# Adding each expert's weighted rows to the residual rows in memory by accumulating scatters

**Trace summary.** How to read it: one execution, slowest core, us unless ns; L and a number is a source line. 1 busy time by engine, 2 the same in 40 slices (tenths; PEclk the granted TensorE clock), 3 DMA queues, 4 the chain that set the end, 5 groups by cost and what they waited for, 6 DMA issues and landing times.

```text
span 667.3 us, 10785 instructions
## 1 busy us (share of the span) xinstructions
PE 641.3 (96%) x3660; PEld 535.7 (80%) x3660; DVE 449.6 (67%) x630; ACT 423.0 (63%) x822; POOL 99.6 (15%) x146
## 2 busy tenths in 40 slices
PE   8999999999999999989989999999999999999994
PEld 7998897889789876767888788888888888888761
DVE  5433334324443655644577899999999999999956
ACT  6914545554565455542534788888888888888735
POOL 4312322121110000000014111111100011110034
PEclk9999999999999998988989999999999999999998
DMA  9973432101210231008438999999999999999347
GB/s 310 304 239 89 166 133 96 64 1 64 64 51 31 64 111 63 2 4 317 187 127 243 286 399 400 398 398 399 399 397 397 399 400 400 399 399 402 143 131 280
DMA packets 67575, 152.77 MB, mean 229 GB/s; under 512 B 3636, under 2 KB 15964, under 8 KB 67536
## 3 DMA queue, kind: packets, MB, share of 16 engines
q1 hardware_dynamic: 58544, 121.71, 50.6%
q0 software_dynamic: 8976, 30.54, 12.6%
q10 hardware_dynamic: 16, 0.00, 0.0%
HBM read 135.96 MB, written 17.62 MB: 230 GB/s over the span
## 4 chain that ended last, share of the span: by engine, by line
PE 89%; DVE 5%; ACT 3%; issue 1%; DMA 0%; DVEq 0%; ACTq 0%
PE S L1617 13%; PE S L1619 13%; PE S L1618 13%; PE PJ L1617 10%; PE PJ L1618 9%; PE PJ L1619 9%; PE PO L1790 4%; PE S L1753 3%; PE PO L1791 3%; PE PJ L1909 2%; PE S L2039 2%; PE TX L1776 2%; PE S L1678 1%; DVE w_lo L1198 1%; PE TX L1916 1%
## 5 line engine op out<-in xcount | busy, mean ns | idle before, releaser
L1617 PE MATMUL S<-w_hi,act_hi 128*128 128x512 f32 x384 | 152.4, 397 | 3.2 <-DVE act_lo L1501 1.1
L1619 PE MATMUL S<-w_hi,act_lo 128*128 128x512 f32 x384 | 149.8, 390 | 0.0
L1618 PE MATMUL S<-w_lo,act_hi 128*128 128x512 f32 x384 | 149.5, 389 | 0.0
L1523 DVE TENSOR_TENSOR w_lo<-raw,w_hi 128x1024 fp32r<-128x1024 f32 x90 | 108.7, 1223 | 7.4 <-ACT w_hi L1112 3.0
L1112 ACT ACTIVATE w_hi<-raw 128x1024 fp32r<-128x1024 f32 x90 | 95.4, 1060 | 19.0 <-PE S L1619 19.0
L1617 PEld LDWEIGHTS S<-w_hi,act_hi 128*128 128x128 f32 x384 | 72.1, 188 | 18.1 <-issue 2.0
L1619 PEld LDWEIGHTS S<-w_hi,act_lo 128*128 128x128 f32 x384 | 72.1, 188 | 15.2
L1618 PEld LDWEIGHTS S<-w_lo,act_hi 128*128 128x128 f32 x384 | 72.2, 188 | 14.0
L1617 PE MATMUL PJ<-w_hi,act_hi 128*128 128x256 f32 (+1 forms) x224 | 76.6, 342 | 2.6 <-DVE h L1310 1.4
L1266 DVE TENSOR_TENSOR_SCAN attn_buf<-attn_buf 128x144 f32<-128x144 f32 (+3 forms) x32 | 27.4, 858 | 67.3 <-ACT attn_buf L991 67.3
L1618 PE MATMUL PJ<-w_lo,act_hi 128*128 128x256 f32 (+1 forms) x224 | 71.5, 319 | 0.0
(11 more groups left out here) (254 smaller groups left out, 1118.6 us busy)
## 6 DMA issues: line engine op xcount, KB each, us to landing
raw<-in_w_down_dram SPq DMA_DIRECT2D x31, 1024.0 KB, 14.2
attn_buf<-in_w_gate_dram SPq DMA_DIRECT2D x16, 1024.0 KB, 14.6
raw<-in_w_in_dram SPq DMA_DIRECT2D x11, 1024.0 KB, 11.8
raw<-in_w_gate_dram SPq DMA_DIRECT2D x9, 1024.0 KB, 12.4
raw<-in_w_up_dram SPq DMA_DIRECT2D x9, 1024.0 KB, 12.7
attn_buf<-in_w_up_dram SPq DMA_DIRECT2D x8, 1024.0 KB, 14.2
v_buf<-in_w_up_dram SPq DMA_DIRECT2D x8, 1024.0 KB, 13.9
slot_rows<-rows POOLq DMA_DIRECT2D x15, 512.0 KB, 7.0
```

What stands on the lines that cost most here:

```text
L1523: dve.tensor_tensor(w_lo[:, b, :], raw_half(m, half), w_hi[:, b, :].bitcast(F32), ALU.subtract).then_inc(piece_lo, 1)
L1617: pe.matmul(dst, lh, rh, start=start, stop=False)
L1618: pe.matmul(dst, lh, rl, start=False, stop=False)
L1619: return pe.matmul(dst, ll, rh, start=False, stop=stop)
```

**Starting point.**

| | before |
|---|---|
| time, median of 3 runs | 666.18 us (663.92 to 667.07) |
| the profiled execution, its own time | 668.92 us |
| its span | 667.3 us |
| TensorE busy | 641.3 us (96%) |
| VectorE, ScalarE, GpSimd busy | 449.6, 423.0, 99.6 us |
| mean granted clock of TensorE | 0.982 |
| DMA | 152.77 MB, 229 GB/s over the span |

**Task.**

```python
def hier_moe(x, w_group, w_router, w_gate, w_up, w_down):
    ...
    top_w, top_i = lax.top_k(e_prob, EXPERT_TOP_K)
    top_w = top_w / jnp.sum(top_w, axis=-1, keepdims=True)
    eid = g_idx[:, None] * EXPERTS_PER_GROUP + top_i
    comb = jnp.sum(jax.nn.one_hot(eid, N_EXPERTS, dtype=jnp.float32)
                   * (g_w[:, None] * top_w)[..., None], axis=1)
    y = jnp.zeros((n, d), jnp.float32)
    for e in range(N_EXPERTS):
        hdn = jax.nn.silu(jnp.matmul(xf, w_gate[e])) * jnp.matmul(xf, w_up[e])
        y = y + comb[:, e:e + 1] * jnp.matmul(hdn, w_down[e]).astype(jnp.float32)
    return y.astype(x.dtype).reshape(b, l, d)
...
    h = h + hier_moe(rms_norm(h, ffn_norm[l]), w_group[l], w_router[l], w_gate[l], w_up[l], w_down[l])
    return rms_norm(h, final_norm)[:, N_META:]
```

**Change tried.** Slots carry a weight as well as a token: `pair_of_slot` replaces `token_of_slot`, and the weights of each tile's slots are made by eight small matmuls (`named_w` holds them as three bfloat16 parts). VectorE multiplies the weight into `mid`, the input of the down product. The residual h is stored to `sum_rows` in memory, and the rows of experts 0 to 14 are added to it by scatters that accumulate; each waits for the one before it. Unused slots name rows 512 to 639 of `sum_rows`, which nobody reads, and a gather leaves them out. At the end the four tiles of sums are loaded, and only the last expert's rows are added by TensorE, as a high and a low part.

```diff
-    token_of_slot = nc.dram_tensor("token_of_slot", [SLOTS, 1], I32, kind="Internal").ap()
+    pair_of_slot = nc.dram_tensor("pair_of_slot", [SLOTS, 2], I32, kind="Internal").ap()
     normed_rows = nc.dram_tensor("normed_rows", [TOK, D], F32, kind="Internal").ap()
-    slot_rows = nc.dram_tensor("slot_rows", [SLOTS, D], F32, kind="Internal").ap()
+    sum_rows = nc.dram_tensor("sum_rows", [TOK + P, D], F32, kind="Internal").ap()
...
+            sp.wait_ge(all_added, 1)
+            for t in range(TT):
+                sp.dma_start(h[:, t, :], sum_rows[P * t:P * t + P, :]).then_inc(sums_in[t], 16)
...
-                if 2 <= u < 3 + OVERFLOW:
-
-
-                    i = EXPERTS + u - 3
-                    pool.dma_start(slot_rows[i * P:(i + 1) * P, :], zero_rows).then_inc(st_empty, 16)
-                elif u == 12:
-
-                    pool.wait_ge(st_empty, 16 * (OVERFLOW + 1))
+                if u == 12:
...
+            pool.wait_ge(logit_ps, TT)
+            for i in range(2):
+                pool.memset(xg[i], 0.0).then_inc(xg_clear, 1)
+            pool.wait_ge(xg_clear, 2)
 
             def gather(tokens, buf, done):
                 pool.indirect_dma_start(buf, None, normed_rows,
                                         bass.IndirectOffsetOnAxis(ap=tokens, axis=0),
-                                        bounds_check=TOK - 1).then_inc(done, 16)
-
-            def store_y(e, par, at):
-
-                pool.wait_ge(y_act, at)
-                pool.wait_ge(y_dve, at)
-                pool.dma_start(slot_rows[e * P:(e + 1) * P, :], y[par]).then_inc(st_y[par], 16)
+                                        bounds_check=TOK - 1, oob_is_err=False).then_inc(done, 16)
+
+            def add_rows(tokens, src, done):
+                pool.indirect_dma_start(sum_rows, bass.IndirectOffsetOnAxis(ap=tokens, axis=0), src, None,
+                                        bounds_check=TOK + P - 1, oob_is_err=True, compute_op=ALU.add).then_inc(done, 16)
+
+            def added(e):
+
+                pool.wait_ge(st_y[e % 2], 16 * (e // 2 + 1))
+
+            def add_y(e):
+
+                par = e % 2
+                if e == 0:
+                    pool.wait_ge(st_sums, 16 * TT)
+                else:
+                    added(e - 1)
+                pool.wait_ge(y_act, e + 1)
+                pool.wait_ge(y_dve, e + 1)
+                add_rows(tile_tokens[:, e:e + 1], y[par], st_y[par])
+
+            def weigh(e):
+
+                if e >= 2:
+                    pool.wait_ge(mid_ok, e - 1)
+                pool.tensor_copy(step_w[:, e % 2:e % 2 + 1], slot_w[:, e:e + 1]).then_inc(step_w_ok, 1)
...
+            pool.wait_ge(slot_w_ok, 1)
+            weigh(0)
+            weigh(1)
+            for t in range(TT):
+                pool.dma_start(sum_rows[P * t:P * t + P, :], h[:, t, :]).then_inc(st_sums, 16)
...
+                if s + 1 < EXPERTS:
+                    weigh(s + 1)
                 if s == EXPERTS - 1:
 
                     pool.wait_ge(piece_lo, 2 * (max(n for n in range(step_piece(EXPERTS, 2)) if slot_of(n) == OF_GAIN) + 1))
                     pool.dma_start(gain[:, :], final_norm.rearrange("(a d) -> a d", a=1).to_broadcast(
                         [P, D])).then_inc(ld_gain_next, 16)
-                store_y(s - 1, (s - 1) % 2, s)
-            pool.wait_ge(st_y[0], 16 * (EXPERTS // 2))
-            pool.wait_ge(st_y[1], 16 * (EXPERTS // 2 - 1))
+                add_y(s - 1)
...
-            pool.wait_ge(piece_lo, 2 * step_piece(EXPERTS, 2))
-            for t in range(TT):
-                for c in range(2):
-                    pool.indirect_dma_start(pair_rows(c, t), None, slot_rows,
-                                            bass.IndirectOffsetOnAxis(ap=slot_id[:, c, t:t + 1], axis=0),
-                                            bounds_check=SLOTS - 1).then_inc(pair_in[2 * t + c], 16)
+            pool.sem_inc(all_added, 1)
...
-            y_copy((EXPERTS - 1) % 2, EXPERTS, stores_before(EXPERTS, 0))
+            act.wait_ge(piece_used, down_used(EXPERTS))
+            act.activation(last_hi, y_ps, ACT.Copy).then_inc(y_act, 1)
...
-            dve.tensor_tensor(tile_tokens[:, :], TX[:, EXPERTS:2 * EXPERTS], tile_parts[:, :], ALU.add).then_inc(
-                tiles_ok, 1)
+            link(dve.tensor_tensor(tile_parts[:, :], TX[:, EXPERTS:2 * EXPERTS], tile_parts[:, :], ALU.add))
+            link(dve.scalar_tensor_tensor(out=slot_w[:, :], in0=tile_parts[:, :], scalar=0.0, in1=unused_row[:, :],
+                                          op0=ALU.is_equal, op1=ALU.mult))
+            dve.scalar_tensor_tensor(out=tile_tokens[:, :], in0=tile_parts[:, :], scalar=-1.0, in1=slot_w[:, :],
+                                     op0=ALU.add, op1=ALU.add).then_inc(tiles_ok, 1)
...
+            dve.tensor_copy(pair_info[:, :, :, 1].bitcast(F32), pair_w[:, :, :])
+            left = rt[:, 8, 0, 0:2 * TT]
+            of_pair = pair_w[:, :, :].rearrange("p c t -> p (c t)")
+            for part in range(3):
+                rest_of = of_pair if part == 0 else left
+                link(dve.tensor_copy(w_parts[:, :, part], rest_of))
+                if part < 2:
+                    link(dve.tensor_tensor(left, rest_of, w_parts[:, :, part], ALU.subtract))
+            parts = [P, 2 * TT, 3, EXPERTS]
+            dve.tensor_tensor(named_w, pair.rearrange("p c t n -> p (c t) n").unsqueeze(2).to_broadcast(parts),
+                              w_parts[:, :, :].unsqueeze(3).to_broadcast(parts), ALU.mult).then_inc(named_w_ok, 1)
...
-                dve.tensor_tensor(mid, up_ps, silu, ALU.mult).then_inc(mid_ok, 1)
+                dve.wait_ge(step_w_ok, at)
+                dve.scalar_tensor_tensor(out=mid, in0=up_ps, scalar=step_w[:, par:par + 1], in1=silu, op0=ALU.mult,
+                                         op1=ALU.mult).then_inc(mid_ok, 1)
...
+            dve.wait_ge(slot_w_ps, 1)
+            dve.tensor_reduce(slot_w[:, :].unsqueeze(2), TX[:, 0:3 * EXPERTS].rearrange("p (w n) -> p n w", w=3), AX.X,
+                              ALU.add).then_inc(slot_w_ok, 1)
...
+            dve.wait_ge(y_act, EXPERTS)
+            dve.tensor_tensor(last_lo, y_ps, last_hi.bitcast(F32), ALU.subtract).then_inc(y_dve, 1)
...
                 dve.wait_ge(last_ps, t + 1)
-                dve.wait_ge(pair_in[2 * t], 16)
-                link(dve.scalar_tensor_tensor(out=h[:, t, :], in0=pair_rows(0, t), scalar=pair_w[:, 0, t:t + 1],
-                                              in1=S[:, t % 2, :], op0=ALU.mult, op1=ALU.add))
-                dve.wait_ge(pair_in[2 * t + 1], 16)
-                dve.scalar_tensor_tensor(out=h[:, t, :], in0=pair_rows(1, t), scalar=pair_w[:, 1, t:t + 1],
-                                         in1=h[:, t, :], op0=ALU.mult, op1=ALU.add).then_inc(combined, 1)
+                dve.wait_ge(sums_in[t], 16)
+                dve.tensor_tensor(h[:, t, :], S[:, t % 2, :], h[:, t, :], ALU.add).then_inc(combined, 1)
...
             turn_rows(1, 16, 2)
+            pe.wait_ge(named_w_ok, 1)
+            for i in range(2 * TT):
+                last = pe.matmul(TX[:, 0:3 * EXPERTS], at_slot[:, i // TT, i % TT, :],
+                                 named_w[:, i, :, :].rearrange("p w n -> p (w n)"), start=(i == 0), stop=(i == 2 * TT - 1))
+            last.then_inc(slot_w_ps, 1)
             gate_up(0, 0, 2 * FIRST_GU, (2, 3))
+            pe.wait_ge(slot_w_ok, 1)
             turn_mid(0, 1)
...
-            def sum_up(t, left, right, start):
-                for half in range(2):
-                    c = slice(512 * half, 512 * half + 512)
-                    last = pe.matmul(S[:, t % 2, c], left, right[:, c], start=start, stop=not start)
-                return last
-
+            pe.wait_ge(y_act, EXPERTS)
+            pe.wait_ge(y_dve, EXPERTS)
             for t in range(TT):
                 if t >= 2:
                     pe.wait_ge(combined, t - 1)
-                sum_up(t, ident[:, :], h[:, t, :], True)
-                if t == 0:
-
-                    pe.wait_ge(y_act, EXPERTS)
-                    pe.wait_ge(y_dve, EXPERTS)
-                sum_up(t, share_t[:, P * t:P * t + P], y[(EXPERTS - 1) % 2], False).then_inc(last_ps, 1)
+                for half in range(2):
+                    c = slice(512 * half, 512 * half + 512)
+                    pe.matmul(S[:, t % 2, c], share_t[:, P * t:P * t + P], last_hi[:, c], start=True, stop=False)
+                    last = pe.matmul(S[:, t % 2, c], share_t[:, P * t:P * t + P], last_lo[:, c], start=False, stop=True)
+                last.then_inc(last_ps, 1)
 
 
 # ---- launch: one core; inputs and outputs as the reference has them ----
```

More of the change, by code:

```diff
@@ L37 @@
 REL_N = KEYS - 1 + P
-CONSTS = 18
+CONSTS = 20
 OVERFLOW = 7
@@ L280, in hybrid_layer @@
         slot_base = sb("slot_base", [P, EXPERTS])
-        token_id = sb("token_id", [P, TT], I32)
+        pair_info = sb("pair_info", [P, 2, TT, 2], I32)
         slot_id = sb("slot_id", [P, 2, TT], I32)
```

(72 more changed lines are left out.)

**Effect.** Slower: a run takes 1.4% more time than it did.

The changed kernel took 674.49 us (median of 4 runs, 673.22 to 674.71) against 665.05 us before (4 runs on the same chip, 662.91 to 667.07). The ratio is 1.0138, with a 95% interval of 1.0100 to 1.0177: slower by about 1.4%. The profiled execution took 674.71 us, with a span of 673.0 us.

The account below looks back on a forecast made before the run. The prediction took TensorE to bound the kernel through the expert stage, with DMA saturated. It summed +2.6 us at the start, nothing in the middle and -2.9 us in the tail to about zero: 666.5 us, between 661 and 677.

Parts of the forecast that it names:

- The start of the stage: Start of the expert stage: the reduce delays the next w_lo splits, 2.2 us lost, 2.6 with two more small operations.
- The middle: Middle of the expert stage: adds carry as many bytes as stores, gathers skip unused rows; TensorE was expected to notice neither.
- The tail: After the last add: first sum at about 650.8, first to fourth square 7.65 instead of 10.17 us; 2.9 us gained.
- The way to slower that was named: Near the end: accumulating rows cost DMA about three times stored ones, starving TensorE; about 680 us; slower overall given 0.33.

**Why the prediction was right on the ends and wrong in the middle.**

The main cause of the 9 us: a row of 4096 B that DMA adds to memory holds its engine 327 ns, a row that it writes 161 ns. An add of 128 rows on 16 engines so costs 2.62 us of DMA time in place of 1.29. The queues had no time to spare: before the change DMA was busy throughout the expert stage. From 480 to 540 us the queue of the weights brought 20.39 MB where TensorE used 21.35 (60 us by 17.68 us a step, 6.29 MB each), and the difference came from the lead, the pieces loaded ahead of TensorE. With the adds it brought 19.83 MB, the lead ran out between the products of experts 10 and 11 (543 and 561 us), and from there TensorE waited for weights again and again, the last time until about 633 us. The stage, from the product of expert 0 to that of expert 15, took 273.47 us in place of 264.08; up to 1.7 us of the difference are a granted clock of 0.83 from 630 to 640 us, behind one of those waits. With scatters that write in place of adding, and nothing else changed, the queue brought 20.99 MB, the stage took 264.25 us and the kernel 663.88 us, beside 665.41 for the kernel before on the same chip and 674.49 for the changed kernel.

The packets of the weights' queue show the lead run out. The lead at the product of an expert is here what TensorE still uses until the product of expert 15 (6.29 MB an expert) less what that queue still brings until then:

| MB at the product of expert | 0 | 3 | 6 | 9 | 12 |
|---|---|---|---|---|---|
| the kernel before | 9.2 | 6.7 | 5.9 | 5.0 | 4.1 |
| the changed kernel | 9.3 | 5.1 | 3.4 | 1.4 | -0.2 |
| its scatters write in place of adding | 9.2 | 5.4 | 5.1 | 4.8 | 4.4 |
| its residual rows stored about 25 us sooner | 9.8 | 6.5 | 4.9 | 3.0 | 1.1 |
| its reduce of the slot weights behind two weight splits | 10.6 | 6.1 | 4.4 | 2.6 | 0.2 |

In the changed kernel it reaches nothing at the product of expert 11 (0.0), and the step before that product is the first that takes longer (18.2 us in place of 17.68).

- The start of the stage. The forecast was a loss of 2.6 us, since VectorE's reduce of the slot weights stands ahead of the weight splits. It was 1.9 us from the first gate product to the product of expert 0 (14.11 against 12.18). The mechanism was right and the size somewhat high: the reduce ended at 361.60, the first split followed, and TensorE waited 1.52 us behind 0.36 us of new small matmuls.
- The middle, the step that failed, put it at nothing: "The adds carry as many bytes as the stores and read their targets too; the gathers skip unused rows. I expect TensorE to notice neither." The gathers do shrink, to about 75 of 128 rows, which gives back 53 rows at 161 ns on 16 engines, 0.5 us a step. The adds take 1.3 us a step more. The net of 0.8 us over 13 or 14 steps is about 11 us of DMA time. The view before had shown both what to price it against (DMA busy throughout, 399 GB/s) and a sign of little slack: loads of 1 MB took 11 us to land early in the stage and 17 us late. The forecast went by bytes alone, named DMA saturated and gave the dearer row a place only among its rivals.
- The residual stores and the late loads, which the forecast left out of the middle altogether, use up the same lead. The four stores are 2.1 MB; issued about 25 us sooner, where DMA was 0.37 busy in the changed kernel (330 to 345 us), they gave back 3.6 us (670.91 us). With the reduce behind two of the splits the kernel took 671.41 us. An estimate from the lead fits both: at expert 3's product it is 1.5 and 1.0 MB larger than in the changed kernel, which at the 330 GB/s of the weights' queue (19.83 MB in 60 us) is 4.4 and 3.1 us; the stages are 4.0 and 4.5 us shorter, the second with up to 1.7 us from the clock. But where the scatters write, early stores bring nothing: 664.56 us with them, 663.88 without.
- The tail. The forecast was a gain of 2.9 us; it was 2.6 (30.84 us behind the product of expert 15, against 33.45). The loads of the sums went out 7.3 us behind the last add's issue (forecast: 6 to 9 to its landing), the first of them let VectorE start 3.7 us later (forecast: 3), and the first sum ended 6.1 us behind TensorE's last down product, where it had been 6.5. The squares of tiles one and four are 7.18 us apart (forecast 7.65), where they had been 10.17.
- The way to slower that was named was the right one in kind: a dearer row that starves TensorE near the end. It put the price at three times and the time at 680 us; the price is 2.03 times and the time 674.49. The time lies within the stated range, but the value of 666.5 us came from a sum that lacked this term, and the range was wide enough to hold a time that its working did not lead to.

The Trainium skill, in DMA: Bandwidth & Descriptors, Rules for kernel authors, states that an accumulating DMA reads its destination and writes it later. The doubled time of a packet agrees with a read and a write in turn; no run here takes the two apart.

What stays open: how much each later load adds in the kernel with the later reduce. That its loads start earlier and its lead is larger is shown; that this is the whole of its gain beside the clock is an estimate. The early stores and the later reduce were each told from the changed kernel by 10 runs beside 4, and the intervals of their ratios to the kernel before overlap a little with that of the changed kernel.

**What to carry to other kernels.**

Price a DMA that accumulates by the time that it holds an engine, not by its bytes: here twice that of a plain write of the same rows. Where DMA is busy throughout a stage that TensorE seems to bound, compare the bytes of weights that arrive in a stretch with those used in it: if fewer arrive, the stage lives on a lead. Ask whether the lead lasts to the end of the stage, as it did here before the change (4.1 MB at expert 12); where it does not, the DMA time added and the loads issued later are paid in waits of TensorE, as here. A transfer with no deadline belongs in a stretch where DMA is idle, and a small reduce behind the work that frees buffers.

**What the runs showed of the hardware.**

- Packets of 4096 B: 327 ns accumulated, 159 to 161 ns written or gathered, in the same queue. While an add ran, all 16 engines stayed busy and moved about 250 GB/s in place of 400.
- The busy share of DMA did not tell the two apart (1.04 before, 1.05 after, 480 to 540 us); GB/s did (399 and 373), and the time of a packet.
- An indirect scatter of 128 rows held GpSimd 4.6 us when it accumulated and 4.0 us when it wrote, while the direct store of the same rows had taken 0.59. On the last one, with less traffic, it was 1.58 and 0.99. The 4.0 us did not lengthen the kernel: with scatters that write it took 663.88 us.
- Two copies of one column by GpSimd took 2.24 us in the changed kernel and 0.30 us with the later reduce. What differed was what VectorE did at that time (weight splits from 361.52 us, reading two buffers, in the first; a subtraction that reads PJ and a buffer in the second); it was not tried further.
- Behind a wait of TensorE in the changed kernel (0.42 us busy from 630 to 632 us) the granted clock fell to 0.50 (1.2 GHz) from 634 to 636 us, and it was 1.00 again from 638 us.
